# Probability scalings of the second attention: from GpSimd to DVE (three of four tiles) and ACT (the fourth)

**Profiler page.** The page is one execution under the profiler, slowest core; times in us unless marked ns, Lnnn a source line. Parts: engine busy times, 40 slices in busy tenths (PEclk is TensorE's granted clock), DMA queues, the critical chain, the costliest instruction groups (busy, mean ns, idle before and its releaser), DMA issues. The chain is left out here.

```text
span 3051.1 us, 37429 instructions
## 1 busy us (share of the span) xinstructions
PE 2991.6 (98%) x13534; PEld 2431.6 (80%) x13534; DVE 1701.6 (56%) x2387; ACT 1110.1 (36%) x1724; POOL 314.9 (10%) x254
## 2 busy tenths in 40 slices
PE   7999999999999999999999999999999998989999
PEld 6888888778888887888888888888888775678887
DVE  6555565565655557555556455555546668463334
ACT  4222333562322234322232454232223545552223
POOL 1000200000200024000030000200003215500000
PEclk9999999999999999999999999999999999999999
DMA  5242222113323222432222212343222410122222
GB/s 184 90 150 97 90 90 90 58 58 111 145 97 138 97 86 87 151 138 102 88 100 97 82 39 78 110 145 138 97 94 79 167 69 29 42 70 97 96 97 82
DMA packets 86809, 301.58 MB, mean 99 GB/s; under 512 B 10272, under 2 KB 19616, under 8 KB 85536
## 3 DMA queue, kind: packets, MB, share of 16 engines
q1 hardware_dynamic: 86688, 300.02, 28.2%
HBM read 297.88 MB, written 2.10 MB: 98 GB/s over the span
## 5 line engine op out<-in xcount | busy, mean ns | idle before, releaser
L1134 PE MATMUL proj<-u_hi,w_hi 128*128 128x512 f32 x2616 | 1028.3, 393 | 28.2 <-DVE u_lo L1590 19.2
L1135 PE MATMUL proj<-u_lo,w_hi 128*128 128x512 f32 x2616 | 1020.3, 390 | 0.0
L1136 PE MATMUL proj<-u_hi,w_lo 128*128 128x512 f32 x2616 | 1020.3, 390 | 0.0
L1585 DVE TENSOR_TENSOR w_lo<-raw,w_hi 128x1024 fp32r<-128x1024 f32 (+4 forms) x567 | 658.2, 1164 | 493.7 <-ACT w_hi L657 484.3
L657 ACT ACTIVATE w_hi<-raw 128x1024 fp32r<-128x1024 f32 (+4 forms) x567 | 536.6, 955 | 340.7 <-PE proj L1136 219.1
L1134 PEld LDWEIGHTS proj<-u_hi,w_hi 128*128 128x128 f32 x2616 | 492.4, 188 | 140.3 <-issue 26.0
L1135 PEld LDWEIGHTS proj<-u_lo,w_hi 128*128 128x128 f32 x2616 | 492.6, 188 | 103.8 <-issue 2.9
L1136 PEld LDWEIGHTS proj<-u_hi,w_lo 128*128 128x128 f32 x2616 | 492.4, 188 | 103.1
L1134 PE MATMUL proj<-a_hi,w_hi 128*128 128x512 f32 x936 | 368.1, 393 | 3.1 <-DVE w_lo L1585 1.5
L1136 PE MATMUL proj<-a_hi,w_lo 128*128 128x512 f32 x936 | 364.8, 390 | 0.0
L1135 PE MATMUL proj<-a_lo,w_hi 128*128 128x512 f32 x936 | 364.5, 389 | 0.0
(11 more groups left out here) (459 smaller groups left out, 2905.7 us busy)
## 6 DMA issues: line engine op xcount, KB each, us to landing
raw<-in_ffn_gu SPq DMA_DIRECT2D x174, 512.0 KB, 3.2
raw<-in_in_w SPq DMA_DIRECT2D x68, 512.0 KB, 3.2
raw<-in_ffn_dn SPq DMA_DIRECT2D x64, 512.0 KB, 3.2
raw<-in_ff SPq DMA_DIRECT2D x64, 512.0 KB, 3.2
gate<-in_ada SPq DMA_DIRECT2D x8, 3072.0 KB, 11.5
raw<-in_ffn_dn SPq DMA_DIRECT2D x32, 384.0 KB, 3.0
raw<-in_in SPq DMA_DIRECT2D x18, 512.0 KB, 3.2
raw<-in_mla_out SPq DMA_DIRECT2D x16, 512.0 KB, 3.2
```

The lines of the kernel that those rows point to most:

```text
L1134: pe.matmul(out, w_h, x_h, start=first, stop=False)
L1135: pe.matmul(out, w_h, x_l, start=False, stop=False)
L1136: return pe.matmul(out, w_l, x_h, start=False, stop=last)
L1585: dve.tensor_tensor(wt(w_lo, slot, slot.tiles), wt(raw, slot, slot.tiles), wt(w_hi, slot, slot.tiles).bitcast(F32), ALU.subtract).then_inc ...
```

**Timings so far.**

- median of 3 runs: 3053.54 us (3052.41 to 3055.01)
- the profiled execution's own time: 3052.88 us
- its span in the trace: 3051.1 us
- PE matmul busy: 2991.6 us (98%)
- DVE busy: 1701.6 us (56%)
- ACT busy: 1110.1 us (36%)
- GpSimd (POOL) busy: 314.9 us (10%)

**Task.**

```python
def one_block(i):
    ...
    ss = jnp.einsum('bgrqd,bgqnkd->bgrqnk', qb, k_sel).astype(f32) - slopes[..., None] * d_s
    ss = jnp.where(d_s >= 0, ss, NEG)
    p_s = jax.nn.softmax(ss.reshape(ss.shape[:4] + (-1,)), axis=-1).reshape(ss.shape)
    o_s = jnp.einsum('bgrqnk,bgqnkd->bgrqd', p_s, v_sel)
    ...
    sw = jnp.einsum('bgrqd,bgkd->bgrqk', qb, kwb).astype(f32) - slopes * d_w
    sw = jnp.where(ok, sw, NEG)
    o_w = jnp.einsum('bgrqk,bgkd->bgrqd', jax.nn.softmax(sw, axis=-1), vwb)
    gb = lax.dynamic_slice_in_dim(gates, q0, Q_BLOCK_2, axis=4)[..., None]
    return gb[0] * o_c + gb[1] * o_s + gb[2] * o_w
```

**Modification.** The scaling of tiles 0, 1 and 2 of every step is done by DVE, right behind the reciprocal and the gate product of the same step; the scaling of tile 3 is done by ACT, in place, as a copy with a scale. GpSimd scales nothing any more in this stage. The semaphore that counted scaled tiles is split in two, one for each engine, and PE's transposes wait for the one that belongs to the tile.

```diff
+        p2_dve, p2_act = sem("p2_dve"), sem("p2_act")
...
+        scaled = lambda g, i: (p2_dve, 3 * g + i + 1) if i < 3 else (p2_act, g + 1)
...
-            def scale(g):
-
-                pool.wait_ge(ginv2, g + 1)
-                for i in range(4):
-                    pool.tensor_scalar(prob(g, i), prob(g, i), esum(g, i), None, ALU.mult).then_inc(p2_ready, 1)
-
-            for g in range(2):
-                scale(g)
...
-            for g in range(2, STEPS):
-                scale(g)
...
+            def scale(g):
+                act.wait_ge(ginv2, g + 1)
+                act.activation(prob(g, 3), prob(g, 3), ACT.Copy, scale=esum(g, 3)).then_inc(p2_act, 1)
...
                     for i in range(4):
                         exp_2(0, i)
+                    scale(0)
...
             for i in range(4):
                 exp_2(1, i)
+            scale(1)
...
                 if behind is not None:
                     copy_2(behind, 2)
+                if 3 <= g <= STEPS:
+                    scale(g - 1)
                 if g < STEPS:
                     exp_2(g, 2)
                     exp_2(g, 3)
...
             def turn2(g, i):
                 n = turn_no(g, i)
-                pe.wait_ge(p2_ready, 4 * g + i + 1)
+                pe.wait_ge(*scaled(g, i))
...
             def gated(g):
                 j, qt, w = step(g)
                 dve.wait_ge(exp2, 4 * g + 4)
-                dve.reciprocal(esum(g, 0, 4), esum(g, 0, 4)).then_inc(inv2, 1)
-                dve.wait_ge(inv2, g + 1)
+                link(dve.reciprocal(esum(g, 0, 4), esum(g, 0, 4)))
                 inv = esum(g, 0, 4).rearrange("p (b g) -> p b g", b=2)
                 dve.tensor_tensor(inv, inv, gates4[:, qt, 1:3, :, j], ALU.mult).then_inc(ginv2, 1)
+                dve.wait_ge(ginv2, g + 1)
+                for i in range(3):
+                    dve.tensor_scalar(prob(g, i), prob(g, i), esum(g, i), None, ALU.mult).then_inc(p2_dve, 1)
```

More of the change, by code:

```diff
@@ L258, in build @@
         cs_sub = sem("cs_sub")
-        s2_done, max2, exp2, inv2 = sem("s2_done"), sem("max2"), sem("exp2"), sem("inv2")
-        ginv2, p2_ready, t2_done, o2_done, o2_ready = (sem(n) for n in ("ginv2", "p2_ready", "t2_done", "o2_done", "o2_ready"))
+        s2_done, max2, exp2 = sem("s2_done"), sem("max2"), sem("exp2")
+        ginv2, t2_done, o2_done, o2_ready = (sem(n) for n in ("ginv2", "t2_done", "o2_done", "o2_ready"))
+        p2_dve, p2_act = sem("p2_dve"), sem("p2_act")
         pt_act, pt_dve = sem("pt_act"), sem("pt_dve")
```

**After the run.** New time over old: 1.0046, so close to no change.

The changed kernel takes 3069.19 us (median of 5 runs, 3066.60 to 3072.87) against 3053.54 us before. The ratio is 1.0046, with a 95% interval of 1.0036 to 1.0057: 14 us slower, about twice the forecast of +6.5 us, and above its range of 3054 to 3065 us. The profiled execution took 3066.60 us, with a span of 3064.8 us, 13.7 us more than before; it is the quickest of the five.

The account below looks back on a forecast made before the run. PE was taken to bound the whole kernel, sharing that role with DVE inside the second attention. 7.5 + 2.0 - 3.0 = +6.5 us gave 3060 us, 8 times in 10 between 3054 and 3065.

Parts of the forecast that it names:

- 2.5 us in each of three passes: Second attention's wide steps: DVE scalings ahead of the copy releasing the value products, 3.4 us, counted as 2.5, three times: +7.5.
- 2.0 us at the start: Start of the stage, DVE busy 9.90 us of 10: scalings of step 1 (1.2 us) and unhidden others add about 2.0 us.
- 3.0 us back at the end: Tail from 2617.64: of 7.3 us in which the last transposes wait for GpSimd, some 3 return through earlier scaling.
- DVE and not GpSimd limits the loop beside PE: Score loop of the second attention: GpSimd, 9.08 us of 10 busy, works ahead of the transposes; DVE stands in the middle.
- A scaling of 512 columns costs DVE 0.48 us: DVE's added scalings: 0.48 us for 512 columns; estimated 0.40, 0.32 and 0.25 us for 384, 256 and 128.
- what fits into the gaps in which DVE waits for PE's value products would not: Not-slower case: DVE's added work fits its waits for value products; only start 2.0 and tail 3.0 remain, 3052.5 us.
- The delay costs its own duration: Three passes of the second attention: DVE's delay entered the sum as 2.5 us each, with no term for PE's clock.

**Why the prediction was right in its direction and short by half.**

**The main cause of the measured loss is DVE's added work in the three wide steps of each pass over a head pair, paid twice: each pass takes 2.5 to 2.9 us longer because PE waits, chiefly for DVE, and in two passes PE's clock fell after these waits, so that the following value products took 2.6 and 2.9 us longer.** A pass is the four steps of one head pair, and its value products are PE's products of the probabilities with the values. The forecast of 3060 us was added up from 2.5 us in each of three passes, 2.0 us at the start and 3.0 us back at the end. In the profiled executions, from before to after the change, the end moves by 13.7 us:

| where | us | forecast |
|---|---|---|
| start of the stage, up to the score products of the fourth step | +1.3 | +2.0 |
| delay of PE in three passes, the slow value products left out | +2.6, +2.5, +2.9 = +8.0 | +7.5 |
| value products at the lower clock, two passes | +2.6, +2.9 = +5.5 | none |
| last transposes | -0.7 | -3.0 |
| last value products, now at the higher clock | -1.7 | (in the -3.0) |
| a later chain of transposes, partly at the lower clock | +1.3 | none |

Not all of it is DVE's. With ACT's part of the change alone (ACT scales the fourth tile, GpSimd the other three) the start took 1.4 us longer and the three passes 0.6, 0.1 and 0.5 us, so the +1.3 us at the start need no scaling on DVE, and the forecast's +2.0 for it came near by luck. The later chain follows a wait of PE for DVE of 8.4 us in both kernels; nothing links its +1.3 us to the change. PE's waits for GpSimd in the kernel before, between 2560 and 2630 us (total, times, longest):

```profile
PE proj L1366 <- POOL ax L628: 0.5, 2, 0.3
PE tr L1366 <- POOL ax L628: 0.3, 1, 0.3
```

- *DVE and not GpSimd limits the loop beside PE.* Right. GpSimd was 91% busy in a stretch of the loop, but in the stretch between 2560 and 2630 us PE waited for it only 0.8 us in all. With ACT's part alone the kernel took 3055.77 us (ratio 1.0009, 0.9999 to 1.0018): most of the loss needs the scalings on DVE.
- *A scaling of 512 columns costs DVE 0.48 us, and the scalings ahead of the copy that releases the value products lengthen a pass by about 2.5 us.* Right: 482 ns, and 2.6, 2.5 and 2.9 us. The three blocks ahead of the copy took 0.69, 1.28 and 1.08 us, 3.05 together, where the forecast counted 3.4; it took 2.5 for what PE would see without working that out, so that the hit is partly luck. The Trainium skill, "VectorE: DVE Perf Modes", section "Mode 2×_2P", says that a one-tensor operation between SBUF operands can handle two elements a cycle even at fp32. The trace fits it in part: the scaling of 512 columns within SBUF takes 482 ns, the copy of 512 columns out of PSUM 692, which is less than a factor of two.
- *The work in the wide steps costs; what fits into the gaps in which DVE waits for PE's value products would not.* Right. With the 256-column steps alone scaled by DVE, in the step where it waits for PE's value products, the kernel took 3055.30 us (ratio 0.9998, 0.9989 to 1.0007), and the second to the fourth pass were no longer than before; the first, which has no value products of an earlier pair to hide behind, took 1.7 us more. Within the wide steps the amount of work counts more than its order: with the same work and the copy put ahead of the scalings the kernel took 3071.29 us (ratio 1.0045), as slow as the change, and with its slow products taken off its passes were still 1.8 and 2.0 us longer than before, where the change has 2.5 and 2.9.
- *The delay costs its own duration.* Wrong, and this is the step that failed: the sum took PE's products at their duration before. In two of three passes PE, which waited for DVE in several short pieces, lost its higher clock, and 16 value products took 4.11 and 4.33 us instead of 2.37; with what stands around them that is the 5.5 us of the table that the forecast put at nothing. With those waits filled by 24 useless transposes the clock stayed at 1.00, the products took 2.38 us, and the kernel took 3061.61 us (ratio 1.0027, 1.0017 to 1.0038): 5.8 us of the 14 by the ratios. The 8.2 us that are left lie much nearer to the forecast's +6.5, whose sum knew nothing of the clock.
- *Some 3 us come back at the tail, whose 7.3 us of transposes wait for GpSimd.* Near in its number, 2.4 us, but by luck. Within these 7.3 us PE waited for GpSimd three times 0.25 us; in the changed kernel it waits 1.4 us there for the copies out of the three PSUM banks, and the transposes gained only 0.7 us. The other 1.7 us came from the last 32 value products (4.53 instead of 6.22 us), by the clock. Why it stayed up there is open: with the copy put first, where GpSimd scales nothing either, they took 6.16 us.

The Trainium skill, "TensorE: Matmul & The Clock Gate", section "What's actually happening", says that PE's clock is gated to one of two rates according to how busy PE has lately been. The trace agrees: the granted clock fell in stretches in which PE waited for DVE, stayed at 1.00 when the same gaps were filled, and the products differed by a factor of up to 1.9 (4.54 against 2.37 us). When it falls is not settled by the waits alone: with ACT's part alone PE had the same waits of 0.18 and 0.66 us in two passes, and its clock fell in one of them. Which execution loses how much varies: the changed kernel's runs lie between 3066.60 and 3072.87 us.

**What to carry to other kernels.**

An engine that is 90% busy is not the limit if little waits for it; look for the engine that works without a gap up to the operation that releases the next stage, and give additional work to it only in the steps in which it waits. When a change makes PE wait in short pieces, count the products behind those waits at the lower clock as a possible part of the price: here it was 5.5 of 13.7 us, in two passes of three. Distances between like operations within one trace help where whole runs scatter: those of the kernel before lie between 3051.02 and 3058.24 us, while two traces of kernels with the same work on DVE gave the same 20.82 us for the first distance.

**What the runs showed of the hardware.**

PE's clock fell after short waits. In the second pass of the changed kernel the longest wait ahead of the fall was 1.33 us: the score products at 2597.84 already took 0.80 us, 0.49 at the full clock. In its first pass PE waited 0.79 us right ahead of the value products, and they took 2.37 us, at the full clock. With 12 transposes in the waits of each of two passes the granted clock stayed at 1.00 in both. What decides between one pass and the next stays open.

The changed kernel's waits of PE for DVE's copies between 2555 and 2650 us (engine, line waited for: us in total, times, longest) are short throughout; below them stand the rows of the second and of the first pass:

```profile
PE proj L1366 <- DVE gate L2185: 2.2, 3, 1.3
PE ot L1379 <- DVE gate L2185: 2.0, 3, 0.8
...
PE tr L1366 <- DVE gate L2185: 1.3, 1, 1.3
```

```profile
2597.84 0.80 PE L1355 MATMUL sc<-ax 64*128 64x128 f32 x4
```

```profile
2578.25 1.07 PE L1379 MATMUL ot<-ux,rope_table 31*64 31x512 f32 x4 [0.79 <-DVE gate L2185]
2579.25 2.37 PE L1384 MATMUL ot<-gate,ax 128*64 128x512 f32 x16
```
